# One-hot compares against numbers in PSUM, softmax and turn moved into the next round, and tables laid out by groups

### Which function is being tuned?

```python
s1 = jnp.einsum('bshd,hnd->bshn', q[..., :half], peer_k1)
s2 = jnp.einsum('bshd,hnd->bshn', q[..., half:], peer_k2)
v1, i1 = lax.top_k(s1, 16)
v2, i2 = lax.top_k(s2, 16)
cand = (v1[..., :, None] + v2[..., None, :]).reshape(bsz, seq, 8, 256)
sc, ci = lax.top_k(cand, 16)
experts = i1[ci // 16] * 128 + i2[ci % 16]      # take_along_axis
gates = jax.nn.softmax(sc, axis=-1)
# for every token t, its 128 experts:
z = jnp.einsum('td,tkd->tk', h2, peer_u[experts])
act = jax.nn.gelu(z) * gates
y2 = jnp.einsum('tk,tkd->td', act, peer_v[experts])
```

### What does the change do?

- A matmul with the identity copies the row of numbers (counter) to PSUM bank 7, held until the early tiles end; the compares read it there and no longer from SBUF.
- Per eight tokens, VectorE compares only tokens 4 to 7 of the key side in one operation (ScalarE scales these), and makes tokens 0 to 3 in four operations that compare and scale at once.
- In a search round the eight multiplies per side become one. The softmax of round tk runs in round tk+1, and its turn after ten early tiles of round tk+1; the turn of the last round stays behind it.
- gate_table and early_table are laid out by groups, so that a group's load is contiguous and the gate table's write is cut into pieces of 512 bytes.
- Three early tiles stay behind the gate table, where there were six; three rows of peer_v are gathered before the down products, where there were eight, and the next ones two at a time.

```diff
-TAIL_TILES = 6
+TURN_AT = 10
+TAIL_TILES = 3
...
-    "gate_table": (WIDE // STAGE_TOKENS, NKEYS, NKEYS * STAGE_TOKENS),
-    "early_table": (EXPERT_TILES, P, WIDE),
+    "gate_table": (EXPERT_GROUPS, P, WIDE // STAGE_TOKENS, GROUP * STAGE_TOKENS),
+    "early_table": (EXPERT_GROUPS, P, GROUP * WIDE),
...
@@ TensorE
+            bank, empty = banks.take_at(COUNTER_BANK, "counter")
+            pe.wait_ge(empty)
+            pe.do.matmul(bank[:, 0:P], identity, counter, start=True, stop=True).then_inc(*pe.sig("counter_kept"))
+            banks.give(("counter",), ("hot_scaled", HOTS[-1]))
+            banks.held[COUNTER_BANK] = True
...
+            def turn(tk):
+                bank, empty = banks.take("peer_turned", tk)
+                pe.wait_ge(empty, at("gate_soft", tk))
+                for j in range(3):
+                    last = pe.do.transpose(bank[:, j * P:(j + 1) * P], parts3[:, j * HK:(j + 1) * HK], identity)
...
-                fill(ahead, ROUND_TILES[tk] - 4)
-                if tk:
...
+                fill(ahead, TURN_AT - 4)
+                if tk > 1:
+                    turn(tk - 1)
+                fill(ahead, ROUND_TILES[tk] - TURN_AT)
+            turn(TT - 1)
...
@@ ScalarE
             for tk in range(TT):
+                if tk:
+                    soft(tk - 1)
                 fill(ahead, 4)
...
+                fill(ahead, TURN_AT - 4)
+                if tk > 1:
+                    turned(tk - 1)
+                fill(ahead, ROUND_TILES[tk] - TURN_AT)
+            soft(TT - 1)
+            turned(TT - 1)
...
@@ VectorE, gate table
-            numbers = counter.unsqueeze(1).to_broadcast([P, HOT, P])
+            dve_soft(TT - 1)
+            numbers = banks.tile("counter")[:, 0:P].unsqueeze(1).to_broadcast([P, HOT, P])
...
-                dve.wait_ge(empty, at("peer_turned_copy", TT - 1))
+                dve.wait_ge(empty, at("peer_turned_copy", m * HOT // P))
...
-                dve.do.tensor_tensor(hot[:, 1], numbers, side[0], ALU.is_equal).then_inc(*dve.sig("hot", m))
+                dve.do.tensor_tensor(hot[:, 1, 4:], numbers[:, 4:], side[0][:, 4:], ALU.is_equal).then_inc(*dve.sig("hot", m))
                 dve.do.tensor_tensor(hot[:, 0], numbers, side[1], ALU.is_equal).then_inc(*dve.sig("dve_step"))
-                dve.wait_ge(at("hot", m))
-                dve.do.tensor_tensor(hot[:, 1, 0:4], hot[:, 1, 0:4], side[2][:, 0:4], ALU.mult
-                                     ).then_inc(*dve.sig("hot_scaled", m))
+                for t in range(4):
+                    key, gate = [turned3[:, k, HOT * m + t:HOT * m + t + 1] for k in (0, 2)]
+                    dve.do.tensor_scalar(hot[:, 1, t, :], numbers[:, 0, :], key, gate, ALU.is_equal, ALU.mult
+                                         ).then_inc(*dve.sig(*(("hot_scaled", m) if t == 3 else ("dve_step",))))
...
@@ VectorE, search round
+                if tk and g == SOFT_AT:
+                    dve_soft(tk - 1)
...
-                for hd in range(PEER_HEADS):
-                    pv = pk[:, hd * TOPK:(hd + 1) * TOPK, :]
-                    dve.do.tensor_tensor(pv, pv, ti[:, hd, side, :].unsqueeze(1).to_broadcast([P, TOPK, TOPK]), ALU.mult
-                                         ).then_inc(*dve.sig("dve_step"))
-                    if hd % 2:
-                        fill(dots)
+                dve.do.tensor_tensor(pk4, pk4, ti[:, :, side, :].unsqueeze(2).to_broadcast([P, PEER_HEADS, TOPK, TOPK]),
+                                     ALU.mult).then_inc(*dve.sig("dve_step"))
+                fill(dots, 2)
...
@@ GpSimd
-            fill(rows, V_FIRST)
+            fill(rows, len(near))
             for n in range(EXPERT_GROUPS):
                 for i in range(4):
                     pool_split(min(2 * W["P", "down", n][0] + i + AHEAD, 2 * len(chunks) - 1))
-                    fill(rows)
+                    fill(rows, 2 if 4 * n + i < V_RING - len(near) - 3 else 1)
```

More of the change, by code:

```diff
@@ L2649, in build @@
         u_rows = [place(f"rows_y{j}", 12288 + 2048 + j * D, D) for j in range(2)] + near
-        v_rows = [place(f"rows_arena{j}", A + 12288 + j * D, D) for j in range(5)] + near
+        v_rows = near + [place(f"rows_arena{j}", A + 12288 + j * D, D) for j in range(5)]
         V_FIRST = len(v_rows)
@@ L2657, in build @@
         HOTS = range(P // HOT, T // HOT)
+        COUNTER_BANK, SOFT_AT = 7, 6
         LAST_GATE = 2 * HOTS[-1] + 1
@@ L2699, in sp_early @@
                 sp.wait_ge(at("gelu", g, c))
-                sp.do.dma_start(early_table[k], early.tile(g, c)).then_inc(*sp.land(f"early_written{k % 5}", g, c))
+                sp.do.dma_start(early_table[g][:, c * WIDE:(c + 1) * WIDE], early.tile(g, c)).then_inc(*sp.land(f"early_written{k % 5}", g, c))
                 yield
@@ L2719, in u_due, with rows_at @@
             return U_RING + 1 + (TT - 1) * ROUND_DOTS + MIDDLE_DOTS * (t - searched) // MIDDLE_TILES
+        def rows_at(n):
+            if n == 0:
+                return 0
+            return HK // EXPERT_GROUPS + (n % 8 == 4)
         def acc_bank(tk, half):
@@ L2736, in pe_peer @@
                 last.then_inc(*pe.sig("own_rows", j))
-            ahead = early_product()
+            bank, empty = banks.take_at(COUNTER_BANK, "counter")
[3 more added lines that the diff above has]
+            banks.held[COUNTER_BANK] = True
+            ahead = early_product()
+            def turn(tk):
[3 more added lines that the diff above has]
+                    last = pe.do.transpose(bank[:, j * P:(j + 1) * P], parts3[:, j * HK:(j + 1) * HK], identity)
+                last.then_inc(*pe.sig("peer_turned", tk))
+                banks.give(("peer_turned", tk), ("peer_turned_copy", tk))
             def scores(tk):
@@ L2776, in pe_peer @@
             run(ahead)
+            banks.held[COUNTER_BANK] = False
             pe_experts()
@@ L2844, in act_peer, with soft, turned @@
             g3 = parts3[:, 2 * HK:3 * HK]
+            def soft(tk):
+                act.wait_ge(at("best_centered", tk))
+                act.do.activation(g3, g3, ACT.Exp).then_inc(*act.sig("best_exp", tk))
+            def turned(tk):
+                act.wait_ge(at("peer_turned", tk))
+                act.do.copy(turned3[:, :, tk * P:(tk + 1) * P], banks.tile("peer_turned", tk)[:, 0:3 * P]
+                            .rearrange("p (k t) -> p k t", k=3)).then_inc(*act.sig("peer_turned_copy", tk))
             for tk in range(TT):
+                if tk:
+                    soft(tk - 1)
                 fill(ahead, 4)
@@ L2848, in act_peer @@
                     scores(tk + 1)
[L2849 to L2855, removed]
+                fill(ahead, TURN_AT - 4)
[4 more added lines that the diff above has]
+            turned(TT - 1)
             for m in range(HOTS[0], HOTS[-1] + 2):
                 if m <= HOTS[-1]:
-                    act.wait_ge(at("hot", m), at("peer_turned_copy", TT - 1))
+                    act.wait_ge(at("hot", m))
                     for t in range(4, HOT):
@@ L2900, in act_expert_loads @@
                         at("hidden_low", PM, n - 2, GROUP - 1) if n > 1 else at("gate", LAST_GATE))
-            act.do.dma_start(lates[n % 2], early_table[n * GROUP:(n + 1) * GROUP].rearrange("c p t -> p c t")
+            act.do.dma_start(lates[n % 2].rearrange("p c t -> p (c t)"), early_table[n]
                              ).then_inc(*act.land(f"lates_landed{n % 2}", n))
             act.wait_ge(table_written(N_BLOCKS - 2), table_written(N_BLOCKS - 1))
-            act.do.dma_start(gates[n % 2].rearrange("p b a t -> p b (a t)"), gate_table.rearrange("b p n -> p b n")
-                             [:, :, n * GROUP * STAGE_TOKENS:(n + 1) * GROUP * STAGE_TOKENS]
+            act.do.dma_start(gates[n % 2].rearrange("p b a t -> p b (a t)"), gate_table[n]
                              ).then_inc(*act.land(f"gates_landed{n % 2}", n))
@@ L2946, in dve_peer @@
                 dve_search(tk, dots if tk else iter(()))
-            numbers = counter.unsqueeze(1).to_broadcast([P, HOT, P])
+            dve_soft(TT - 1)
+            numbers = banks.tile("counter")[:, 0:P].unsqueeze(1).to_broadcast([P, HOT, P])
+            dve.wait_ge(at("counter_kept"))
             for m in HOTS:
                 hot, empty = hots.take(m)
-                dve.wait_ge(empty, at("peer_turned_copy", TT - 1))
+                dve.wait_ge(empty, at("peer_turned_copy", m * HOT // P))
                 side = [turned3[:, k, HOT * m:HOT * (m + 1)].unsqueeze(2).to_broadcast([P, HOT, P]) for k in range(3)]
-                dve.do.tensor_tensor(hot[:, 1], numbers, side[0], ALU.is_equal).then_inc(*dve.sig("hot", m))
+                dve.do.tensor_tensor(hot[:, 1, 4:], numbers[:, 4:], side[0][:, 4:], ALU.is_equal).then_inc(*dve.sig("hot", m))
                 dve.do.tensor_tensor(hot[:, 0], numbers, side[1], ALU.is_equal).then_inc(*dve.sig("dve_step"))
-                dve.wait_ge(at("hot", m))
```

(40 more changed lines are left out.)

### Where does the old version spend its time?

How to read it: one execution, slowest core, us unless ns; L and a number is a source line. 1 busy time by engine, 2 the same in 40 slices (tenths; PEclk the granted TensorE clock), 3 DMA queues, 4 the chain that set the end, 5 groups by cost and what they waited for, 6 DMA issues and landing times.

```text
span 3685.9 us, 47845 instructions
## 1 busy us (share of the span) xinstructions
PE 3273.2 (89%) x18419; PEld 2768.8 (75%) x18419; DVE 2310.7 (63%) x3744; ACT 1438.1 (39%) x2272; POOL 1726.7 (47%) x930
## 2 busy tenths in 40 slices
PE   6987888999999888999797858998998888999996
PEld 6876667888776676888576735898988887887784
DVE  4275647555544647522586684379899994787675
ACT  4544433223433434233453144233334663333333
POOL 6742323444321323444333022467876555887782
PEclk9998999999999999999898679999999999999998
DMA  5520213444221213423120002268876777999992
GB/s 195 173 70 19 87 58 114 139 147 142 92 63 46 92 58 115 137 92 103 66 70 7 2 30 73 91 231 288 293 284 237 271 266 277 348 346 340 340 339 99
DMA packets 313426, 575.31 MB, mean 156 GB/s; under 512 B 13296, under 2 KB 240624, under 8 KB 295280
## 3 DMA queue, kind: packets, MB, share of 16 engines
q1 hardware_dynamic: 204208, 369.13, 28.8%
q0 software_dynamic: 42432, 152.78, 11.5%
q10 hardware_dynamic: 66560, 50.34, 4.5%
HBM read 515.57 MB, written 56.62 MB: 155 GB/s over the span
## 4 chain that ended last, share of the span: by engine, by line
PE 55%; DVE 20%; POOL 10%; issue 9%; ACT 3%; DMA 2%; POOLq 0%; DVEq 0%; SPq 0%; ACTq 0%
PE bank L463 12%; PE bank L464 12%; PE bank L465 12%; POOL split_low L449 7%; PE twin L463 3%; PE twin L464 3%; PE twin L465 3%; DVE arena L2953 2%; PE bank L544 2%; DVE arena_rw L2260 2%; DVE arena L2952 1%; DVE rows_near L2925 1%; POOL rows_arena L3086 1%; DVE arena L2955 1%; DVE arena L3038 1%
## 5 line engine op out<-in xcount | busy, mean ns | idle before, releaser
L449 POOL TENSOR_TENSOR split_low<-weights,split_high 128x1024 fp32r<-128x1024 f32 x554 | 1366.0, 2471 | 1631.7 <-ACT split_high L441 1628.0
L463 PE MATMUL bank<-normed_high,split_high 128*128 128x384 f32 (+1 forms) x1992 | 736.2, 370 | 40.5 <-issue 23.3
L464 PE MATMUL bank<-normed_low,split_high 128*128 128x384 f32 (+1 forms) x1992 | 726.3, 365 | 0.0
L465 PE MATMUL bank<-normed_high,split_low 128*128 128x384 f32 (+1 forms) x1992 | 725.7, 364 | 0.0
L441 ACT CAST split_high<-weights 128x1024 fp32r<-128x1024 f32 x554 | 568.6, 1045 | 302.1 <-PE bank L465 153.0
L463 PEld LDWEIGHTS bank<-normed_high,split_high 128*128 128x128 f32 x1992 | 379.8, 191 | 86.9 <-issue 45.3
L464 PEld LDWEIGHTS bank<-normed_low,split_high 128*128 128x128 f32 x1992 | 379.6, 191 | 39.4 <-issue 1.7
L465 PEld LDWEIGHTS bank<-normed_high,split_low 128*128 128x128 f32 x1992 | 378.6, 190 | 39.8
L463 PE MATMUL bank<-split_high,wide_hidden_high 128*128 128x512 f32 x768 | 302.0, 393 | 32.1 <-POOL split_low L449 29.3
L464 PE MATMUL bank<-split_low,wide_hidden_high 128*128 128x512 f32 x768 | 300.1, 391 | 0.0
L465 PE MATMUL bank<-split_high,wide_hidden_low 128*128 128x512 f32 x768 | 299.9, 391 | 0.0
(11 more groups left out here) (625 smaller groups left out, 6543.4 us busy)
## 6 DMA issues: line engine op xcount, KB each, us to landing
weights<-in_w_ff SPq DMA_DIRECT2D x64, 1024.0 KB
weights<-in_peer_u SPq DMA_DIRECT2D x64, 1024.0 KB
weights<-in_peer_v SPq DMA_DIRECT2D x64, 1024.0 KB
weights<-in_cond_w SPq DMA_DIRECT2D x24, 1024.0 KB
early_table<-branch SPq DMA_DIRECT2D x128, 192.0 KB
gate_table<-arena SPq DMA_DIRECT2D x12, 2048.0 KB, 7.7
lates<-early_table ACTq DMA_DIRECT2D x32, 768.0 KB, 9.1
gates<-gate_table ACTq DMA_DIRECT2D x32, 768.0 KB
```

The costliest lines, as they stand in the source:

```text
L449: pool.do.tensor_tensor(lo, raw_unit(u), hi.bitcast(F32), ALU.subtract).then_inc(*pool.sig("split_low", u))
L463: pe.do.matmul(o, ah, bh, start=first, stop=False)
L464: pe.do.matmul(o, ah, bl, start=False, stop=False)
L465: return pe.do.matmul(o, al, bh, start=False, stop=last)
```

### How long did it take before?

| what | before |
|---|---|
| median of 3 runs | 3677.94 us (3677.23 to 3688.01) |
| profiled execution, its own time | 3687.16 us |
| its span | 3685.9 us |
| TensorE busy | 3273.2 us, 89% |
| VectorE busy | 2310.7 us, 63% |
| GpSimd busy | 1726.7 us, 47% |
| ScalarE busy | 1438.1 us, 39% |
| HBM read, written | 515.57 MB, 56.62 MB |
| mean granted TensorE clock | 0.946 of full speed |

### Did it help?

Faster: a run takes 2.4% less time than it did.

| what | before | after |
|---|---|---|
| median | 3681.49 us (3677.23 to 3688.01, 4 runs) | 3594.63 us (3585.09 to 3596.67, 4 runs) |
| ratio, 95% interval | | 0.976 [0.9741, 0.9778] |
| span of the profiled execution | 3685.9 us | 3593.8 us |
| mean granted TensorE clock | 0.946 | 0.951 |

The kernel became 86.9 us faster. Four stretches are cut out of the traces by the first and last start of three lines: the matmuls of the scores, of the gate table and of the wide down products. The end of the last stretch is the end of the span. All are in us.

What follows compares the result with a forecast made beforehand. TensorE, with tiles to run throughout, was held up by waits for VectorE and GpSimd; VectorE never rested in the gate table's stage. Gains of 27 + 25 + 8 + 10 = 70 us gave 3608 us, range 3580 to 3642.

Steps and rivals of the forecast that it cites:

- The gate table's stage: Where the gate table is made: cheaper VectorE compares and scaling let TensorE gain its wait, about 27 us.
- the four fused operations: In the gate table's stage: VectorE's four small compare-and-scale operations per eight tokens, estimated at 0.2 us each.
- A pass of eight tokens: In the gate table's stage: VectorE's compares and scaling for eight tokens take 2.7 us in place of 4.17.
- The rounds: In the search rounds: one long multiply per side and a turn ten tiles later gain 25 of 33.8 us waited.
- The start of the down products: As the down products begin: fewer row gathers stand before GpSimd's split, which gains 8 us.
- The tables by groups: In the down products: the layout by groups gives next to nothing, since TensorE is nearly always busy there.
- The clock: Behind TensorE's waits: some of the lowered clock goes away with the waits, 10 us.
- The way in which it would end slower: 512-byte writes delay weights, the lost PSUM bank stalls TensorE: 2 us per pass, about 3700 us; slower had chance 0.02.

### Why the prediction came out as it did

The kernel got 86.9 us faster, where 70 us were forecast. The time of 3594.6 us lies in the range, but two steps failed: the tables laid out by groups were put at next to nothing and gave about 20 us, and the fewer gathers were put at 8 us for a reason that the trace doesn't bear out. The terms for the search rounds, the gate table's stage and the clock, 62 us together, stand against 70.1 us in the traces; for the down products 8 us were forecast, and 29.4 us came.

The main causes of the gain are three: the numbers of the compares in PSUM, the gate table laid out by groups, and the shorter search rounds with their later end. With the numbers back in SBUF alone the kernel took 3620.0 us (25 us more), with gate_table laid out as before alone 3616.4 us (22 us more), with the turn put back to the end of its round alone 3607.5 us (13 us more).

- **The gate table's stage: 27 us forecast as TensorE's wait gained.** Right in cause, and in size for the wait: for the one-hot tiles TensorE waits 2.5 us, where it was 29.8. The stage with the tail behind it (the time from the last gate matmul to the first down matmul, from which three early tiles moved into the stage) fell by more, from 252.5 to 215.5 us; waits for ScalarE's copies went too, from 4.2 to 0.5 us. What was read from the rows, that an operation with one operand in PSUM isn't slowed beside GpSimd, is what the run with the numbers in SBUF shows: 220.4 us again for the stage, as before the change (220.2), and compares of up to 3411 ns beside a median of 1212. One size in it was wrong without harm: the four fused operations were put at 0.2 us each and take 0.34 us from one to the next (1.36 us for four). A pass of eight tokens is 3.0 us, not 2.7, and no shorter than an unhindered one of before (2.88 us). TensorE bounds the stage now, so that isn't seen.
- **The rounds: 25 us forecast, 33 us measured.** Right in cause, and somewhat low. The wait at the three ends fell from 33.8 to 3.2 us. The forecast gave no shares to its two reasons, VectorE's shorter round and the later turn. With the turn alone put back the rounds took 452.7 us, between 469.9 before and 436.8 after: the later turn took 16 us, and what else changed in the rounds 17. How much of these 17 is the one multiply no run shows: with the turn moved, splitting it into eight again left the kernel at 3594.7 us.
- **The start of the down products: 8 us forecast, as fewer gathers stand before GpSimd's split.** This step failed. The wait of 13.2 us there did go, but GpSimd had issued its last gather 15.5 us before that split and stood idle for ScalarE's part of it. Last to come were the second group's gates, 19.3 us from their issue to VectorE's product with them (10.3 us after the change): VectorE took four gathered rows first and then still waited 6.7 us, and ScalarE's cast and its split came behind the product. With the gathers alone as before the kernel took 3597.4 us, 2.7 us more, which the intervals don't separate from nothing, and a wait of 7.3 us came back; there VectorE waited 6.4 us for rows, which the changed kernel doesn't take at this place, and no more for the gates.
- **The tables by groups: next to nothing forecast, since TensorE is nearly always busy in the down products.** This is the step that failed by most: with gate_table alone laid out as before the kernel is 22 us slower. A busy share of 96 to 99% was taken for full. The count of matmuls in equal stretches tells it better: 419 to 436 in 100 us before, 443 after, so 2 to 5% was to be had of some 500 us. The rows that named the cause were there, 73.8 us of VectorE's waits in the down products for the gates' load, but VectorE didn't seem to bound anything. It does through ScalarE: the late product of early tiles and gates delays the cast, the cast delays the split of the next weights in ScalarE's order, and GpSimd and TensorE follow. With gate_table alone as before one such load, landing after 29.2 us, made TensorE wait 9.0 us at once.
- **The clock: 10 us forecast.** About that much, as an estimate, and part of the stretches above. In the stretch of 2900 to 2950 us the granted clock was 0.93 before and 1.00 after. From the rounds to the start of the down products (2363 to 3130 us, and 2370 to 3080 us after) the matmuls ran at the lower of the clock's two levels, 1.2 GHz, for 28.5 us before, behind TensorE's waits, and for 11.6 us after. One gate matmul follows the other after 213 ns there and after 112 ns at the upper level (medians before the change), so some 8 us came back.
- **The way in which it would end slower: 512-byte writes hold up the weights, and the missing PSUM bank makes TensorE wait.** Neither came. The writes do cost, 10.4 us to landing where it was 7.7, and the DMA share there is 0.99, but TensorE was busy 50.00 of 50 us in that stage, and its waits for ScalarE's copies fell from 4.2 to 0.5 us.

What the single runs don't account for is about 24 of the 87 us. Most of it is the 17 us of the rounds that stay gained with the turn put back, and the 9.4 us of the tail, whose three tiles went into the gate table's stage; with the numbers back in SBUF the tail is as short as after the change, 23.0 us, and the tiles fill waits of TensorE. The tail was not run by itself. Nor was the other form of the scaling (the key compare of all eight tokens from PSUM, then a multiply): that the token-by-token form won nothing is argued from the length of the passes and from the stage's 220.4 us with the numbers in SBUF.

### What carries over to other kernels?

Where GpSimd works beside VectorE, compare the median and the longest of a VectorE group, not only its mean: a median at full speed with a tail of one GpSimd instruction is a wait on the other engine, and an operand in PSUM took it away here. A table that is written once and read once can be cut into small pieces on the side where the DMA engines have room, here the writes, and read in long ones where they are full. An engine that is busy 97% of the time can still give 3%: count its operations in equal stretches, and follow the waits of the engines that feed it, one event at a time and not by their totals. With only the gathers of peer_v put back ScalarE waited 240.9 us for VectorE's products from 3060 to 3560 us, about as much as with only gate_table's layout put back (244.8 us), but TensorE waited 1.0 us for GpSimd's split there and not 13.5; ScalarE's longest waits were 8.9 and 18.6 us.

### What did the runs show of the hardware?

- Operations with two SBUF inputs (128x1024, f32) took 1.21 us alone and up to 3.42 us when a GpSimd split of 2.4 to 2.9 us stood in the way; with one input in PSUM they took 1.210 to 1.221 us in all 48 cases. A fused operation with a single SBUF tensor input waited too: 334 ns median, 2425 ns at most, against 396 to 409 ns with that input in PSUM. In the down products, where the product of early tiles and gates reads both from SBUF, the change left such waits: 547 ns in the median, 3462 ns at most.
- GpSimd waits as well: its split took a mean of 2921 ns in the gate table's stage before and 2389 ns after (2850 to 3050 and 2850 to 3000 us).
- The gates' loads in pieces of 512 bytes took about 90 us of all DMA engines for 25.17 MB: with gate_table alone as before the queue of early tiles and gates (q10) has 4.4% of 3614.8 us = 159 us, and the early tiles in it take half of the 133 us of the kernel after, which leaves 92 us; the records of the pieces add up to 89 us. In long pieces the same bytes take about 66 us. The Trainium skill, page "DMA: Bandwidth & Descriptors", section "Specifications", gives 512 bytes as the smallest transfer at line rate; here pieces of just that size took 1.4 times as long, and the measurement decides.
